# One 32x32 block inversion in place of two 16x16 ones, and the first attention turns in another order

## The diff under test

The diagonal blocks that VectorE inverts are 32x32, in one solve for all 8 chunks, and level 4 with its products, turns and masks is gone. ScalarE copies the diagonal blocks out; before, VectorE masked and reduced them. All chunks are prepared first; the solve follows, with 146 projection slices placed beside it; the 18 matmuls that kept TensorE busy ahead of the levels are gone. The constants of attention and the first gate quarters are loaded inside the delta stage. In attention's first turns the copies of values lie elsewhere among ScalarE's operations, two of them move there from VectorE, and in turn 4 VectorE does the compressed softmax ahead of the stick-breaking part.

```diff
--- before.py
+++ after.py
...
-G_SECTIONS = (("tri", P), ("dneg", P), ("ones", P), ("eye", HALF)) + (("d16", HALF), ("l4", HALF), ("l5", HALF))
+G_SECTIONS = (("dneg", P), ("d32", HALF), ("l5", HALF), ("tri", P), ("ones", P))
+G_KEPT = P + 2 * HALF
...
-        SOLVED = 16
+        SOLVED = 32
...
-        D16 = at("D16", 170.25, [TB, GH, SOLVED])
-        blA, R, outer = (at(n, kb, [SOLVED, SOLVED]) for n, kb in (("blA", 172.25), ("R", 173.25), ("outer", 174.25)))
+        D32 = at("D32", 170.25, [TB, GH, SOLVED])
+        blA, R, outer = at("blA", 154.25, [SOLVED, SOLVED]), at("R", 164.25, [SOLVED, SOLVED]), at("outer", 174.25, [256])
...
-        GROUPS, GT = 2, TB // 2
         blk_in = nc.dram_tensor("blk_in", (TB, P, GH, SOLVED), F32).ap()
-        blk_out = nc.dram_tensor("blk_out", (GROUPS, P, SOLVED, SOLVED), F32).ap()
+        blk_out = nc.dram_tensor("blk_out", (P, SOLVED, SOLVED), F32).ap()
         PAIRS = TB // 2
-        LV = range(4, 7)
+        LV = range(5, 7)
...
-        FILL = {"tokB": 14, "xzB": 6, "y4B": 6, "z4B": 6, "t4B": 6, "y5B": 6, "z5B": 6, "t5B": 6, "y6B": 6, "z6B": 3} | {
-            n: 8 for n in SCAN}
-        weights = [10] * (TB - 1) + [44] + [FILL.get(n, 0.5) + (24 if (q, n) == (0, "z6B") else 0) for q in range(PAIRS) for n in PE_STEPS]
-        FIRST_SLICES = 36
+        FILL = {"tokB": 14, "xzB": 6, "y5B": 6, "z5B": 6, "t5B": 6, "y6B": 6, "z6B": 3} | {n: 8 for n in SCAN}
+        weights = [10] * (TB - 1) + [24] + [FILL.get(n, 0.5) for q in range(PAIRS) for n in PE_STEPS]
+        FIRST_SLICES, BESIDE_SOLVE, SOLVE_AT = 36, 146, POINTS.index("0tokB")
         fixed, flexible = sum(weights[:TB]), sum(weights[TB:])
-        SCALE = (SLICES - FIRST_SLICES - fixed) / flexible
+        SCALE = (SLICES - FIRST_SLICES - fixed - BESIDE_SOLVE) / flexible
         slices_after = [FIRST_SLICES + sum(weights[:i + 1]) if i < TB else
-                        FIRST_SLICES + fixed + round(sum(weights[TB:i + 1]) * SCALE) for i in range(len(weights))]
...
+                        FIRST_SLICES + fixed + (BESIDE_SOLVE if i >= SOLVE_AT else 0) + round(sum(weights[TB:i + 1]) * SCALE)
+                        for i in range(len(weights))]
...
+            def blocks_stored(t):
+
+                pre_set(sp, "blocks", t)
+                sp.dma_start(blk_in[t], D32[:, t]).then_inc(blk_stored, 16)
...
             for piece in range(AHEAD_IN):
                 piece_in(piece)
-            for q in range(AHEAD_IN):
-                if q == 1:
-                    blocks_in(0)
-                if q == 2:
-                    blocks_out(0)
-                piece_out(q)
-                piece_in(q + AHEAD_IN)
-                if q == 2:
-                    blocks_in(1)
-            blocks_out(1)
+            for t in (0, 1):
+                blocks_stored(t)
+            piece_out(0)
+            piece_in(4)
+            for t in range(2, 6):
+                blocks_stored(t)
+            piece_out(1)
+            for t in (6, 7):
+                blocks_stored(t)
+            blocks_in()
+            piece_in(5)
+            piece_out(2)
+            piece_in(6)
+            piece_out(3)
+            piece_in(7)
+            blocks_out()
+            sp.wait_ge(ss_ok, GH)
+            sp.wait_ge(gs_p, 1)
+            sp.dma_start(consts[:, G_KEPT:o], A["c_nsa"]).then_inc(n_in, 16)
...
+                if piece - AHEAD_IN == NST - 4:
+
+                    GP.wait(sp, 3, "y5B")
+                    for i in range(GRAW):
+                        load_gate(sp, i)
...
-                    idle_slices(pe, slices_before("0tokA"), 18)
                     PV.wait(pe, PAIRS - 1, "aB")
...
-                            if l + 1 < LV[-1]:
-                                step(f"t{l}{x}", turn_pairs(bank(ab, 0), ZC[ab]))
-                            else:
-                                step(f"t{l}{x}", turn(bank(ab, 0)[TOP, :, TOP], Z[ab][TOP, :, TOP], ident[TOP, TOP]))
+                            step(f"t{l}{x}", turn(bank(ab, 0)[TOP, :, TOP], Z[ab][TOP, :, TOP], ident[TOP, TOP]))
...
+            def diagonal(t):
+
+                PV.wait(act, t // 2, "a" + "AB"[t % 2])
+                for r in range(0, P, SOLVED):
+                    last = copy(D32[r:r + SOLVED, t], AC[t][r:r + SOLVED, :, r % HALF:r % HALF + SOLVED])
+                last.then_inc(pre_act, 1)
             for q in range(PAIRS):
                 for ab, x in enumerate("AB"):
                     catch_up(f"pre{2 * q + ab}")
                     PV.wait(act, q, "dg" + x)
-                    nc.scalar.activation(DT[ab][:], DT[ab][:], ACT.Exp).then_inc(pre_exp, 1)
+                    nc.scalar.activation(DT[ab][:], DT[ab][:], ACT.Exp).then_inc(pre_act, 1)
+                if q:
+                    diagonal(2 * q - 1)
+                diagonal(2 * q)
+            diagonal(TB - 1)
...
-                    PV.wait(dve, q, "a" + x)
-                    PV.done(tt(U[ab][:], AC[t][:], mask("d16"), ALU.mult))
-                    PV.wait(dve, q, "m" + x)
-                    PV.done(nc.vector.tensor_reduce(D16[:, t], U[ab][:].rearrange("p h (m i) -> p h i m", i=SOLVED), AX_X, ALU.add))
-
-            def solve(g):
-
-                if g:
-                    dve.wait_ge(out_stored, 16 * g)
+
+            def solve():
+
                 flat = R[:].rearrange("p j i -> p (j i)")
                 dstep(nc.vector.memset(flat, 0.0))
                 dstep(nc.vector.memset(flat[:, 0:SOLVED * SOLVED:SOLVED + 1], 1.0))
-                dve.wait_ge(blk_loaded, 16 * GH * (g + 1))
+                dve.wait_ge(blk_loaded, 16 * GH)
                 for j in range(SOLVED - 1):
                     n, w = j + 1, SOLVED - 1 - j
-                    prod = outer[:, 0:n, 0:w]
+                    prod = outer[:, 0:n * w].rearrange("p (n w) -> p n w", w=w)
...
-            for q in range(PAIRS - 1):
+            for q in range(PAIRS):
                 decay(q)
                 prepare(q)
-            decay(PAIRS - 1)
-            solve(0)
-            prepare(PAIRS - 1)
             for q in range(PAIRS):
-                levels_of(q, lambda: solve(1) if q == 0 else None)
+                token_major(q)
+                if q == 0:
+                    solve()
+                levels_of(q)
                 scan(q)
...
-            sp.dma_start(consts[:, 0:o], A["c_nsa"]).then_inc(n_in, 16)
...
-                dve_values(dve, 4)
-                dve_values(dve, 5)
...
+                act_values(act, 4)
                 CP.wait(act, 0, "turned")
                 CA.done(nc.scalar.activation(pcT[:].rearrange("p h n -> p (h n)"), PS[:, 6, :], ACT.Copy))
+                act_values(act, 5)
...
+                if h == 0:
+                    act_values(act, 0)
                 if not odd and during(s, SU):
                     SB.wait(act, s, "copy")
                     if s >= 2:
                         SB.wait(act, s - 2, "prefix")
                     SB.done("abs", nc.scalar.activation(l, z, ACT.Abs))
+                    if h == 0:
+                        act_values(act, 1)
                     SB.wait(act, s, "abs")
                     SB.done("exp", nc.scalar.activation(l, l, ACT.Exp, scale=-1.0))
                 act_cmp(act, h)
                 act_keys(act, h)
+                if h == 1:
+                    act_values(act, 2)
                 if odd and during(s, SU):
                     SB.wait(act, s, "exp")
                     SB.done("log", nc.scalar.activation(l, l, ACT.Ln, bias=1.0))
+                if h == 1:
+                    act_values(act, 3)
...
+                if h == 4:
+                    dve_cmp(dve, h)
...
-                dve_cmp(dve, h)
+                if h != 4:
+                    dve_cmp(dve, h)
```

More of the change, by code:

```diff
@@ L70, in gdn_constants @@
     f = lambda m: m.astype(np.float32)
-    gdn = [f(row <= col), np.where(row <= col, 0.0, NEG).astype(np.float32), np.ones((P, P), np.float32)]
+    sums = [f(row <= col), np.ones((P, P), np.float32)]
+    gdn = [np.where(row <= col, 0.0, NEG).astype(np.float32)]
     row, col = row % HALF, col[:, 0:HALF]
[L73 to L76, removed]
+    gdn += [f(row // 32 == col // 32), f((row // 32 % 2 == 0) & (col // 32 == row // 32 + 1))] + sums
     return np.ascontiguousarray(np.concatenate(gdn, 1))
@@ L686, in build, with pre_set @@
         GP = Steps(sem("gdn_pe"), PE_STEPS)
-        GA = Steps(sem("gdn_act"), both("x3") + [n for l in LV for n in both(f"y{l}", f"x{l}")][:-2] + both("v"))
-        GV = Steps(sem("gdn_dve"), both("scaled") + [n + ab for ab in "AB" for n in ("z3", "u4")] +
-                   [n for l in LV for n in (both("u5") if l == 4 else []) + both(f"z{l}")] +
+        GA = Steps(sem("gdn_act"), both("x4") + [n for l in LV for n in both(f"y{l}", f"x{l}")][:-2] + both("v"))
+        GV = Steps(sem("gdn_dve"), both("scaled") + [n + ab for ab in "AB" for n in ("z4", "u5")] + [n for l in LV for n in both(f"z{l}")] +
                    [n + ab for ab in "AB" for n in ("seen", "u", "sd", "s")])
```

(84 more changed lines are left out.)

## What the kernel has to compute

```python
a_strict = jnp.where(strict, jnp.einsum('bhnid,bhnjd->bhnij', k_beta, k) * decay, 0.0)
t_inv = lax.linalg.triangular_solve(a_strict + eye, jnp.broadcast_to(eye, a_strict.shape),
                                    left_side=True, lower=True)
u = jnp.einsum('bhnij,bhnjd->bhnid', t_inv, v * beta[..., None])
w = jnp.einsum('bhnij,bhnjd->bhnid', t_inv, k_beta * jnp.exp(g)[..., None])
...
kc = jnp.einsum('bnlgd,lde->bnge', k_cmp[:, gidx] + cmp_pk[:, None, :], cmp_wk)
p_cmp = jax.nn.softmax(jnp.where(cmp_valid, s_cmp, MASK_NEG), axis=-1) * cmp_valid
...
cum = jnp.cumsum(jnp.where(causal, jax.nn.log_sigmoid(-z), 0.0), axis=-1)
log_a = jax.nn.log_sigmoid(z) + cum[..., -1:] - cum
```

## Baseline

| | before |
|---|---|
| time of the kernel, median of 3 runs | 737.37 us (735.55 to 787.16) |
| the profiled execution's own time | 734.54 us |
| its span, slowest core (core 7) | 732.7 us |
| spans of cores 0 to 3, and of 4 to 7 | 720.2 to 724.8 us, 730.3 to 732.7 us |
| TensorE busy | 694.5 us (95%) |
| VectorE busy | 415.1 us (57%) |
| ScalarE busy | 293.1 us (40%) |
| GpSimd busy | 152.9 us (21%) |
| TensorE busy, 176 to 200 us | 21.15 of 24 us |
| TensorE busy, 200 to 250 us | 47.76 of 50 us |
| TensorE busy, 250 to 400 us | 150.00 of 150 us |
| TensorE busy, 412 to 450 us | 34.27 of 38 us |
| TensorE busy, 450 to 470 us, granted clock | 14.00 of 20 us, 0.83 |
| TensorE busy, 470 to 500 us, granted clock | 24.84 of 30 us, 0.89 |
| DMA landings in the delta stage (blocks in, their load, solution out, its load) | 3.5, 2.8, 1.7, 2.4 us |

### Profiler output for the unedited kernel

One profiled execution on the slowest core, in us unless ns is written; L12 is line 12 of the kernel. 1 busy time (PEld: TensorE's weight loads), 2 busy tenths in 40 slices (PEclk: granted clock), 3 DMA queues, 4 the chain that ended last, 5 costly groups with the idle time before them and its releaser, 6 DMA issues.

```text
span 732.7 us, 10403 instructions; the slowest of 8 cores (720.2 to 732.7 us)
## 1 busy us (share of the span) xinstructions
PE 694.5 (95%) x4275; PEld 543.9 (74%) x4275; DVE 415.1 (57%) x618; ACT 293.1 (40%) x379; POOL 152.9 (21%) x188
## 2 busy tenths in 40 slices
PE   8999999999899999999999997989999899999996
PEld 6786668888777788787888664646666688788884
DVE  4714305446897533233232456896764597987874
ACT  5612124135121201212112464447644846766662
POOL 2212222246322222223231014460500000000000
PEclk9998998999999999999999998589999989988889
DMA  7926200101123222111118686222262799799950
GB/s 237 285 76 228 92 30 0 62 30 56 65 68 82 63 73 58 59 58 59 58 48 265 217 249 210 58 79 67 85 216 101 238 333 298 216 346 341 339 185 29
DMA packets 31281, 103.65 MB, mean 141 GB/s; under 512 B 12497, under 2 KB 13185, under 8 KB 25090
## 3 DMA queue, kind: packets, MB, share of 16 engines
q1 hardware_dynamic: 31024, 102.89, 44.2%
q10 hardware_dynamic: 210, 0.09, 0.1%
HBM read 94.98 MB, written 8.00 MB: 141 GB/s over the span
## 4 chain that ended last, share of the span: by engine, by line
PE 79%; DVE 15%; ACT 5%; issue 1%; ACTq 0%; DVEq 0%
PE PS L1858 17%; PE PS L735 17%; PE PS L258 14%; PE PS L847 5%; PE PS L1223 4%; PE PS L490 3%; PE PS L1567 2%; PE PS L852 2%; PE PS L1590 1%; PE PS L1574 1%; PE PS L878 1%; PE PS L207 1%; PE PS L478 1%; PE PS L400 1%; DVE cum L1778 1%
## 5 line engine op out<-in xcount | busy, mean ns | idle before, releaser
L1844 DVE TENSOR_TENSOR late_lo<-ring,late_hi 128x2048 fp32r<-128x2048 f32 x41 | 93.6, 2291 | 19.0 <-ACT late_hi L1840 18.8
L236 POOL CAST w_hi<-w_raw 128x256 fp32r<-128x256 f32 (+1 forms) x74 | 36.0, 526 | 270.9 <-PE PS L735 149.1
L735 PE MATMUL PS<-hT_lo,w_hi 128*128 128x512 f32 (+1 forms) x224 | 89.5, 400 | 0.0
L735 PE MATMUL PS<-hT_hi,w_hi 128*128 128x512 f32 (+1 forms) x224 | 89.4, 399 | 0.0
L735 PE MATMUL PS<-hT_hi,w_lo 128*128 128x512 f32 (+1 forms) x224 | 89.3, 399 | 0.0
L1840 ACT ACTIVATE late_hi<-ring 128x2048 fp32r<-128x2048 f32 x41 | 78.0, 1912 | 23.9 <-PE PS L1858 21.3
L241 POOL TENSOR_TENSOR w_lo<-w_raw,w_hi 128x256 fp32r<-128x256 f32 (+1 forms) x74 | 77.7, 1079 | 1.9
L258 PE MATMUL PS<-hT_hi,w_hi 128*128 128x512 f32 x144 | 59.2, 411 | 1.9 <-DVE hT_lo L315 1.9
L258 PE MATMUL PS<-hT_hi,w_lo 128*128 128x512 f32 x144 | 57.9, 402 | 0.0
L258 PE MATMUL PS<-hT_lo,w_hi 128*128 128x512 f32 x144 | 57.7, 400 | 0.0
L735 PEld LDWEIGHTS PS<-hT_hi,w_lo 128*128 128x128 f32 x224 | 42.8, 191 | 7.8
(11 more groups left out here) (347 smaller groups left out, 1384.8 us busy)
## 6 DMA issues: line engine op xcount, KB each, us to landing
ring<-in_w_own SPq DMA_DIRECT2D x42, 1024.0 KB, 10.2
gate_raw<-in_w_own SPq DMA_DIRECT2D x24, 512.0 KB, 5.0
w_raw<-in_w_ctx SPq DMA_DIRECT2D x23, 512.0 KB, 4.0
own_raw<-in_w_own SPq DMA_DIRECT2D x4, 2048.0 KB, 10.5
staged<-staging SPq DMA_DIRECT2D x12, 512.0 KB, 4.2
xin<-in_x SPq DMA_DIRECT2D x8, 512.0 KB, 6.6
svraw<-staged SPq DMA_DIRECT2D x1, 2048.0 KB, 10.4
skT<-staged SPq DMA_DIRECT2D x2, 1024.0 KB, 7.2
```

Source lines behind the costliest of these rows:

```text
L236: cast = nc.gpsimd.tensor_copy(w_hi[b][:, ks], w_raw[b][:, ks])
L735: last = nc.tensor.matmul(PS[:, 6 + half, s.start - 512 * half:512], w[b][:, k, :], r[:, k, s], start=(n == 0), stop=(n == PER_JOB - 1))
L1844: nc.vector.tensor_tensor(late_lo[i % NSPLIT][:], ring[i % NRAW][:], late_hi[i % NSPLIT][:].bitcast(F32), ALU.subtract).then_inc(late_low, 1)
```

## Measured

Change in run time: -0.9%.

The kernel after took 729.4 us (median of 22 runs) where the kernel before, run beside it, took 735.05 us: ratio 0.991, 95% interval 0.9887 to 0.9933. On a second chip it was 716.85 against 722.39 us, ratio 0.9945 (0.9904 to 0.9986). The medians differ by 5.65 and 5.54 us, and the ratios stand for 6.6 and 4.0 us. 18 us were forecast.

What follows compares the result with a forecast made beforehand. TensorE was taken to bound the kernel; 15.2 us of its work dropped in the delta stage and 3 us of attention waits made 18 us, so 719 us was predicted, range 712 to 728.

Steps and rivals of the forecast that it cites:

- The mechanism that was read right: Delta stage: dropping the level that joined 16x16 blocks and the idle matmuls takes 15.2 us off TensorE's path.
- the cover of the solve: Delta stage: 160 projection slices of 0.40 us, 64 us, beside solve and transfers should keep TensorE fed.
- The other side: Delta stage: solve about 23 us plus landings of 10 us or twice that, 33 to 44 us to be covered.
- The rival that was named: Delta stage: solution's transfers queue behind piece stores, TensorE idles 23 us against 15 saved, 746 us; slower by over 2%: 0.03.
- Attention was undersized: Start of attention: of 7.6 us of TensorE waits only 3 us counted as gain, VectorE's chain being nearly full.
- The gate quarters: Start of attention: TensorE's 1.4 us wait for a gate quarter, part of the 7.6 us of which 3 were counted.

## Review

### Why the prediction was wrong

**The mechanism that was read right.** Dropping the level that joins 16x16 blocks takes work off TensorE, which bounds the delta stage. 15.2 us were forecast, half of the busy time of the products and turns and all of that of the idle matmuls. With the elimination stopped after 13 of 31 columns, so that TensorE hardly waits for it, these groups were busy for 11.8 us instead of 26.2, 14.4 us less. The stage took 218.0 us instead of the 229.4 us before, 11.4 us less. TensorE's idle time in it was 1.0 us longer (5.9 against 4.9), and its granted clock was lower, 0.986 against 0.998. On the cores whose clock stayed at 1.00 through the stage it took 215.4 us (two cores) against 228.7 to 229.4 before (four cores), 13.3 to 14.0 us less. So the work was sized nearly right, and the forecast had no term for the clock.

**The step that failed: the cover of the solve.** The prediction said that 160 projection slices of 0.40 us, 64 us, stand beside 33 to 44 us of solve and transfers, so that TensorE stays fed. The 0.40 us, given with the profile before as the time of a slice, is the mean duration of one matmul, and matmuls overlap: successive ones start every 0.227 us in the trace, and 160 took 36.85 us. The product of a mean duration and a count was 1.7 times the truth. The distance could be read before the prediction too: on the chain of the kernel before 28 slices took 6.61 us, 0.236 us each. The Trainium skill, "TensorE: Matmul & The Clock Gate", section "Wait — 56ns, not 53.3ns?", says that start to start, back-to-back matmuls of N columns take N ÷ 2.4 GHz plus about 2.5 ns, 216 ns for 512 columns. The 227 ns of this trace are about 5% more, and it is the measured distance that counts here.

**The other side was also longer.** The solution was on its way for 49.4 us on core 7, from the last copy of a diagonal block (215.6 us) to its first use (265.0). The solve took 27.6 us and not 23; transfers and queue took 21.8 us, just above the upper bound of the forecast (10 to 21). 49.4 less 36.8 is 12.6 us, the wait of 12.7. Of the two errors that of the cover is the larger and the one that decides: 64 us of slices would still have hidden 49.4 us, while 36.85 us would have left up to 7 us uncovered even of the 33 to 44 us that were forecast.

**The main cause of the outcome.** TensorE ran out of slices beside the one long solve and stood for 10.2 to 16.5 us on the different cores, and ran at half clock (0.50, 1.2 GHz) for the first microseconds when work came. The delta stage became 4.4 us longer (229.4 to 233.8) instead of 15 shorter. Two runs show it. With the elimination stopped after 13 of 31 columns the wait was gone, the stage took 218.0 us and the kernel 0.974 of before. With the whole solve and 206 instead of 146 slices beside it the wait was 1.7 to 4.2 us, the stage took 220.1 us and the kernel 713.66 us where before took 729.78. The order of SyncE's queue that this needed, set alone with 146 slices, left a wait of 12.7 to 17.5 us and a time of 718.1 us, where the kernel after on the same chip had 11.4 to 17.2 us and 716.85 us. Against the run with the short solve the stage of the kernel after is 15.8 us longer: 12.8 us are TensorE's idle time (18.7 against 5.9), and the rest goes with the lower clock (0.956 against 0.986), some 2.5 us of it right behind the wait.

**The rival that was named.** The prediction's strongest way to end slower was this very picture, TensorE idle while the solution is under way, but it laid it to transfers queued behind the stores of the pieces, and priced it at 23 us and a slower kernel. The wait was about half of that, and its cause was the shorter cover. With the solve alone cut short, the same queue brought the solution in time on six of the eight cores; one waited 0.6 us for it and one 2.5 us.

**Attention was undersized.** Of 7.6 us of waits in the first turns (4.2 for the compressed softmax, 2.0 for value copies, 1.4 for a gate quarter) 3 us were counted, because VectorE's chain is nearly full there. Attention shrank by 9.9 us (164.8 to 154.9), and with the old order of the turns and the old place of the value copies put back it took 165.4 us and the kernel 1.01 of before. That is more than the waits that were listed. TensorE's idle time in the stage fell by 6.8 us, from 21.9 to 15.1 (21.4 with the old turns). Part of the rest is the clock: windows of 10 us from 440 to 480 us, core 0, before and then after (stretch, us, busy us and instructions of PE, PEld, DVE, ACT, POOL, then granted clock, DMA share, GB/s):

```profile
440.00:450.00 10.00, 5.22 (x47) 3.51 (x43) 8.24 (x10) 5.20 (x8) 0.00 (x0) 0.85 0.80 245
450.00:460.00 10.00, 8.35 (x46) 6.00 (x44) 8.21 (x14) 4.41 (x7) 1.52 (x2) 0.81 0.50 124
460.00:470.00 10.00, 9.23 (x30) 5.32 (x31) 9.79 (x13) 4.54 (x7) 9.55 (x8) 0.83 0.18 53
470.00:480.00 10.00, 5.48 (x21) 3.59 (x20) 9.72 (x18) 6.30 (x10) 7.61 (x8) 0.71 0.19 54
```

```profile
440.00:450.00 10.00, 9.74 (x63) 6.60 (x60) 8.43 (x11) 8.22 (x12) 0.10 (x1) 1.00 0.84 289
450.00:460.00 10.00, 7.37 (x25) 3.98 (x24) 9.79 (x16) 4.44 (x7) 4.86 (x5) 0.83 0.45 123
460.00:470.00 10.00, 5.45 (x27) 3.69 (x26) 9.76 (x14) 7.88 (x11) 9.49 (x9) 0.82 0.20 61
470.00:480.00 10.00, 10.00 (x50) 5.88 (x49) 8.72 (x16) 3.68 (x6) 3.77 (x4) 0.84 0.18 54
```

The mean granted clock of these 40 us rose from 0.80 to 0.87, and TensorE's busy time from 28.3 to 32.6 us. Over the whole stage the clock rose from 0.946 to 0.966 (median of the cores; 0.942 with the old turns), which on the 143 us in which TensorE was busy is about 3 us by estimate. Together with the 6.8 us of idle time that accounts for the 9.9 us. How the idle time divides between the earlier softmax and the copies that left VectorE was not measured.

**The gate quarters** were counted with 1.4 us of waits to lose. After their earlier load TensorE still waited 2.7 us (core 7) and 1.2 us (core 0) for a quarter, where it had waited 1.4 and 1.7 us before. With the old turns and the earlier load no core waited for one, but attention, 165.4 us, was no shorter than the 164.8 us of before.

**The sum.** Forecast: 15.2 and 3, 18 us. Measured by stage: 11.4 gained and 15.8 lost in the delta stage, 9.9 gained in attention, 5.5 us in all. The medians of the two chips differ by 5.65 and 5.54 us. That the sum of two stages meets them so closely is partly luck: on the first chip the first row was 3.9 us shorter and the last 3.8 us longer, and these cancel.

### What to carry to other kernels

When independent work is to cover a latency, price it by the distance between the starts of successive instructions, or by a long stretch divided by its count, never by the mean duration of one pipelined matmul. Making one long solve of two short ones takes a level of joins away but puts the whole latency in one place; the cover has to be moved there too, and it is cheap to do so where it is a number in a table (with 60 more slices there the stage was 13.7 us shorter). A wait on the engine that bounds the stage costs more than its length when the clock falls in it: here 12.8 us of idle time came with 15.8 us of stage. Cut the stages of both kernels at the same instructions on all cores and compare medians: a total of −5.5 us hid +4.4 and −9.9.

### What the runs showed that was not expected

VectorE's steps of the solve took twice as long while GpSimd subtracted in splitting a weight piece. Timelines of the kernel after, core 7, VectorE and then GpSimd (start us, us, instruction):

```profile
232.18 0.47 DVE L1038 TENSOR_TENSOR outer<-blA,R 128x231 f32<-128x231 f32 x1
232.69 0.82 DVE L1040 TENSOR_TENSOR R<-R,outer 128x231 f32<-128x231 f32 x1
...
235.26 0.84 DVE L1038 TENSOR_TENSOR outer<-blA,R 128x247 f32<-128x247 f32 x1
236.13 0.41 DVE L1040 TENSOR_TENSOR R<-R,outer 128x247 f32<-128x247 f32 x1
```

```profile
230.52 1.88 POOL L235 CAST w_hi<-w_raw 128x256 fp32r<-128x256 f32 x4 [6.55 <-PE PS L738]
232.48 3.34 POOL L240 TENSOR_TENSOR w_lo<-w_raw,w_hi 128x256 fp32r<-128x256 f32 x4
```

Operations of the same size took 0.82 to 0.84 us beside GpSimd's subtraction (232.5 to 235.8) and 0.41 us after it, and only 0.07 to 0.12 us more beside its cast. It happened twice in the solve, to eight operations, and added some 3.3 us to its 27.6. No run took GpSimd's work away; that it is the cause rests on the two coincidences in time. The Trainium skill, "SBUF — State Buffer", section "SBUF: two separate sides", says that a VectorE operation with two SBUF inputs and a GpSimd operation that reads SBUF take an exclusive lock on a shared port pair, and the other one blocks. The trace agrees that they collide; here GpSimd's four operations, 3.34 us in all, stretched four VectorE operations by 0.41 us each.

Chips can differ by more than the change is worth: the kernel before took 735.05, 729.78 and 722.39 us on three occasions. Branches and MLP, the same code, took 158.4 us at a granted clock of 0.843 and 144.8 us at 0.972 in two profiles of the kernel after. Only ratios within one chip can be compared.
